# A hybrid decoder layer on eight cores: convolution weights fetched in slices, sample columns interleaved, group norm reordered

### What does this kernel compute?

```
xn = rmsnorm(x, norm1_g);  z = xn @ w_in            # 1024 -> 3*512 + 4*512 columns
b, c, h, q, k, v, g = split(z)
u = c*h;  conv_out = b * (w0*u[t-2] + w1*u[t-1] + w2*u[t])   # conv state of a sequence goes in front
q, k = rope(q), rope(k)/8                           # 8 heads of 64
o, S = retention(q, k, v, S0)                       # decayed, causal, 128-row chunks
o = (o - mean(o)) * rsqrt(var(o) + 1e-5) * ret_norm_g        # per head of 64
x1 = x + concat(conv_out, silu(g)*o) @ w_out
xn = rmsnorm(x1, norm2_g)
x2 = x1 + (silu(xn @ w_gate) * (xn @ w_up)) @ w_down         # 2816 wide
y = rmsnorm(x2, final_norm_g)                       # plus new conv and retention states
```

### Which lines change?

1. **Weights of the convolution in turn.** The weights are stored by branch (h, c, b) within a block. POOL loads block 0 as three slices, each with its own semaphore, and issues the loads of blocks 1, 2, 3 one at a time behind `rsqrt1` of tiles 2, 3, 4. The tables are loaded later, by SP behind tile 8; parameters come first on ACT's queue. The constant -0.5 is now a memset.
2. **No variance step.** `X` has a 1025th column that holds sqrt(D*eps), so ACT's sum of squares already has the eps; POOL takes the power of the sum and the factor 32 is put into the gains (three small DVE products). `var1`, `var2` and the one of the final norm are gone. The pitch of a row in `X` becomes 4,100 bytes.
3. **Convolution order.** The four 64-column items stand between the last 512-column items; projections k and v of tile 0 (now in banks 6 and 7), its rope and decayed values stand ahead of the last item; the loop's q, k, v of item 1 no longer wait for the last item. Norms of later tiles are done one item earlier (`FRONT`).
4. **Retention order.** `t1`, `t2` are doubled, so rope of q and of k don't wait for each other's sum. DVE: rope q, head sums, rope k, centring, state sum, decayed values, sum of squares, normed rows. The eps of the group norm is a 65th column of the squares, so L1154 is gone. POOL: `q_sum`, `k_sum`, `state_decay`, `rsqrt2`, then `gate_centred` (silu(g) times the centred values, in place), `gn_rsqrt`, `key_mask`, `sample_decay`. DVE's normed rows are that product times the root, broadcast. `gate_scale` and `gate_gain` are gone; `ret_norm_g` is applied by ACT, whose copy of the mixed rows becomes four scaled pieces of 128 columns. The sample state is decayed in place, so SP waits for its store before the next load.

The core of the diff:

```diff
-            for cc in range(4):
-                e.dma_start(out=CW[:, cc, :, :].rearrange("p k n -> p (k n)"), in_=cwb[cc]).then_inc(S["d_cw%d" % cc], 16)
+            for br, name in ((2, "h"), (1, "c"), (0, "b")):
+                e.dma_start(out=CW[:, 0, br, :, :].rearrange("p k n -> p (k n)"),
+                            in_=cwb[0][:, 1024 * br:1024 * br + 1024]).then_inc(S["d_cw0" + name], 16)
...
             for t in range(NC_EARLY):
                 rsqrt1(t)
+                if t >= 2:
+                    load_cw(t - 1)
...
-CONV += [(cc, c0, c0 + 512, 2) for c0 in (528, 1040, 1552) for cc in range(4)]
-CONV += [(cc, 2064, 2128, 2) for cc in range(4)]
+CONV += [(cc, c0, c0 + 512, 2) for c0 in (528, 1040) for cc in range(4)]
+
+CONV += [(cc, c0, c1, 2) for (cc, c0, c1) in ((0, 1552, 2064), (0, 2064, 2128), (1, 1552, 2064), (1, 2064, 2128),
+                                               (2, 1552, 2064), (2, 2064, 2128), (3, 2064, 2128), (3, 1552, 2064))]
...
-FRONT = {2: 5, 3: 6, 4: 7, 5: 8, 7: 9, 8: 10, 9: 11, 10: 12, 11: 13, 12: 14, 13: 15, 14: 16, 15: 17}
+FRONT = {1: 5, 2: 6, 4: 7, 5: 8, 6: 9, 7: 10, 8: 11, 9: 12, 10: 13, 11: 14, 12: 15, 13: 16, 14: 17}
...
+                if k == NCONV - 1:
+
+                    w.wait_ge("dve_xt1", 18)
+                    project(0, 6, 1, "pe_k")
+                    project(0, 7, 2, "pe_v")
...
             w.wait_ge("dve_mix", NCONV - 1)
-            project(0, 1, 1, "pe_k")
-            project(0, 2, 2, "pe_v")
-            w.wait_ge("dve_mix", NCONV)
-            w.wait_ge("dve_xt1", 18)
...
             for i in range(1, NORD):
                 q_sum(i)
+                k_sum(i)
                 if i - 1 != SIDX:
                     state_decay(i - 1)
                 if i >= 4:
                     rsqrt2(i - 3)
-                k_sum(i)
+                if i >= 2:
+                    gate_centred(i - 1)
+                    gn_rsqrt(i - 1)
                 if 0 <= i - SIDX - 1 < 8:
                     key_mask(i - SIDX - 1)
-                if i >= 2:
-                    gn_rsqrt(i - 1)
-                    gate_scale(i - 1)
-                gate_gain(i)
...
                 rope_q(i)
+                if i >= 2:
+                    head_sums(i - 1)
+                rope_k(i)
                 if i >= 2:
                     centre(i - 1)
                 if i - 1 != SIDX:
                     state_add(i - 1)
-                if i >= 4:
-                    var2(i - 3)
-                rope_k(i)
-                if i >= 2:
-                    variance(i - 1)
                 decayed_values(i)
                 if i >= 2:
+                    square_sums(i - 1)
                     normed_rows(i - 1)
...
-                e.copy(out=MIXT[:, 4:8, mcol(t):mcol(t) + n],
-                       in_=pbf(3).rearrange("p (k n) -> p k n", k=8)[:, 0:4, :n]).then_inc(S["act_mixt"], 1)
+                w.wait_ge("dve_par", 2)
+                for hp in range(4):
+                    ins = e.activation(out=MIXT[:, 4 + hp, mcol(t):mcol(t) + n],
+                                       in_=pbf(3).rearrange("p (k n) -> p k n", k=8)[:, hp, :n], func=AF.Copy,
+                                       scale=rng[:, hp:hp + 1])
+                ins.then_inc(S["act_mixt"], 1)
...
                     if c + 2 < 8:
+                        w.wait_ge("o_nrs%d" % (c % 2), 16 * (c // 2 + 1))
                         load_s0(c + 2)
```

380 lines of the change are left out of this document (189 added, 191 removed).

### Where does the old version spend its time?

One profiled execution on the slowest core, in us unless ns is written; L12 is line 12 of the kernel. 1 busy time (PEld: TensorE's weight loads), 2 busy tenths in 40 slices (PEclk: granted clock), 3 DMA queues, 4 the chain that ended last, 5 costly groups with the idle time before them and its releaser, 6 DMA issues.

```text
span 920.6 us, 13847 instructions; the slowest of 8 cores (914.2 to 920.6 us)
## 1 busy us (share of the span) xinstructions
PE 821.1 (89%) x4936; PEld 428.3 (47%) x4936; DVE 389.0 (42%) x610; ACT 244.4 (27%) x418; POOL 233.1 (25%) x269
## 2 busy tenths in 40 slices
PE   1698997898988777877999999999999999999996
PEld 0563443444444434433555555555555554444443
DVE  1464534678776776775322222222222212323232
ACT  2385632234342332342311111111111111011010
POOL 2144323355466577564000000000000000000000
PEclk9999997899999999998999999999999999999999
DMA  9839904111211235320254424343122002332311
GB/s 183 204 115 171 218 19 79 40 47 70 85 61 51 79 87 145 115 70 35 94 139 83 83 55 92 59 79 69 26 43 46 1 1 92 115 115 93 124 70 58
DMA packets 22996, 78.52 MB, mean 85 GB/s; under 512 B 2624, under 2 KB 4416, under 8 KB 22160
## 3 DMA queue, kind: packets, MB, share of 16 engines
q0 software_dynamic: 7376, 27.92, 17.8%
...
...
...
## 4 chain that ended last, share of the span: by engine, by line
PE 69%; DVE 12%; issue 7%; POOL 6%; DMA 2%; ACT 2%; DVEq 1%; POOLq 0%; SPq 0%; ACTq 0%
PE pb L870 18%; PE pb L826 17%; PE pb L830 17%; PE pb L655 6%; PE pb L627 4%; PE pb L737 4%; DMA sb_X<-xp 2%; DVE sb_wd L1100 2%; DVE sb_wd L1102 2%; POOL sb_wd L500 2%; POOL sb_gst L520 1%; POOL sb_ht L462 1%; DVE sb_X L1170 1%; POOL sb_wd L528 1%; DVE sb_ht L1066 1%
## 5 line engine op out<-in xcount | busy, mean ns | idle before, releaser
L826 PE MATMUL pb<-sb_xt,sb_gu 128*128 128x422 bf16 (+1 forms) x880 | 176.9, 344 | 3.8 <-DVE sb_wd L1229 3.8
L830 PE MATMUL pb<-sb_xt,sb_gu 128*128 128x422 bf16 (+1 forms) x880 | 176.9, 344 | 0.0
L1237 DVE TENSOR_TENSOR sb_ht<-pb,sb_sgate 128x422 bf16<-128x422 f32 (+1 forms) x110 | 65.9, 599 | 248.3 <-PE pb L830 245.8
L870 PE MATMUL pb<-sb_wd,sb_ht 128*128 128x512 bf16 (+1 forms) x748 | 161.7, 379 | 0.0
L655 PE MATMUL pb<-sb_ht,sb_xt 128*128 128x512 bf16 (+2 forms) x560 | 131.5, 389 | 4.7 <-DVE sb_X L1170 2.9
L990 ACT ACTIVATE sb_sgate<-pb 128x422 f32<-128x422 f32 (+1 forms) x110 | 57.6, 524 | 246.6 <-PE pb L826 246.5
L826 PEld LDWEIGHTS pb<-sb_xt,sb_gu 128*128 128x128 bf16 x880 | 85.6, 97 | 76.3 <-issue 5.2
L830 PEld LDWEIGHTS pb<-sb_xt,sb_gu 128*128 128x128 bf16 x880 | 85.9, 98 | 73.1 <-issue 1.6
L870 PEld LDWEIGHTS pb<-sb_wd,sb_ht 128*128 128x128 bf16 (+1 forms) x748 | 73.6, 99 | 87.9 <-issue 0.4
L627 PE MATMUL pb<-sb_xt,sb_wd 128*128 128x512 bf16 (+2 forms) x576 | 96.6, 332 | 17.5 <-DVE sb_xt L1039 12.7
L655 PEld LDWEIGHTS pb<-sb_ht,sb_xt 128*128 128x128 bf16 (+2 forms) x560 | 54.1, 100 | 68.8 <-issue 13.5
...
## 6 DMA issues: line engine op xcount, KB each, us to landing
sb_X<-xp SPq DMA_DIRECT2D x32, 512.0 KB, 5.0
yp<-sb_X SPq DMA_DIRECT2D x32, 512.0 KB, 2.6
sb_gu<-gub POOLq DMA_DIRECT2D x22, 512.0 KB, 6.2
sb_X<-yp SPq DMA_DIRECT2D x16, 512.0 KB, 3.3
sb_wd<-wdb POOLq DMA_DIRECT2D x11, 512.0 KB, 8.2
...
sb_wd<-cwb POOLq DMA_DIRECT2D x4, 768.0 KB, 21.5
...
```

Source lines behind the costliest of these rows:

```text
L826: ins = e.matmul(PB[bg][:, :c1 - c0], lhsT=GU[:, f % 3, kc, 0:128], rhs=XT[:, kc, 16 + c0:16 + c1], start=(kc == 0), stop=(kc == 7))
L830: ins = e.matmul(PB[bu][:, :c1 - c0], lhsT=GU[:, f % 3, kc, 128:256], rhs=XT[:, kc, 16 + c0:16 + c1], start=(kc == 0), stop=(kc == 7))
L870: ins = e.matmul(PB[bk][:n, :], lhsT=HT[:, f, mcol(t):mcol(t) + n], rhs=WD[:, f, cb * 512:(cb + 1) * 512], start=(f == 0), stop=(f == NFF ...
L1237: e.tensor_tensor(out=HT[:, f, c0:c1], in0=PB[gu_banks(k)[1]][:, :c1 - c0], in1=sgate[:, k % 2, :c1 - c0], op=ALU.mult).then_inc(S["dve_ht ...
```

### How fast was the old version?

| | us |
|---|---|
| three runs | 920.99, 921.84, 1025.18; median 921.84 |
| the profiled execution | 922.14 |
| its span, slowest core (core 2) | 920.6 |
| the other cores' spans | 914.2 to 919.3 |
| PE busy in the span | 821.1 |
| DVE, ACT, POOL busy | 389.0, 244.4, 233.1 |
| mean granted clock of PE, core 2 | 0.980 of full speed (2.4 GHz) |

### What did the forecast say?

Bound: DMA in the front, PE and DVE together in the loop, PE in gate and up. 922.1 less 10 (front), 9.5 (convolution), 17.5 (retention) and 0.3 (last tile) gave 885 us, range 874 to 900.

### Faster or slower?

New time over old: 0.9648, so faster.

| | before | after |
|---|---|---|
| median, four runs of each (us) | 922.32 | 889.41 (888.47 to 890.23) |
| ratio after/before, 95% interval | | 0.9648 (0.9629 to 0.9666), faster |
| profiled execution: time, span (us) | 922.1, 920.6 | 890.2, 888.4 |

The kernel is 3.5% faster; 889.4 lies in the range, 4.4 us above the forecast of 885. The later runs have other executions of the kernel before beside them (medians 920.25 to 921.12); at the ratio 0.9648 the changed kernel is 887.9 to 888.7 on that scale.

A forecast was written before the change was run, and what follows sets the result against it.

The forecast's parts named there:

- Front, -10: Start of the kernel: weights in turn bring tile 3 at 14 and PE's start to 18.3 us, 10 us saved.
- The cover of 7 to 8 us: Front: convolution weight blocks 1 to 3 land 7 to 8 us before the items that need them.
- Rival 2: Front: slower weight blocks, block 2 landing 8 us after its need, cut the gain to about 1; 894 us, chance 0.12.
- Convolution, -9.5: Convolution: earlier norms save 6.3 us and the new item order 4.7, against 1.5 for ACT; together 9.5 (6 to 11).
- the tail: Convolution from item 16's start to the loop's first q: 33.2 us in place of 37.9, 4.7 saved.
- Prompt items, -0.2: Retention loop: the k_sum wait goes but scores wait for the copy of queries and keys; 0.2 us saved per item, five items.
- Sample items, -1.6: Retention loop, bound by DVE-POOL-DVE: ropes save 1.9 us, POOL's order costs 0.3; 15.4 for 17.04, eight items, 12.8 saved.
- Item 9, -3: Retention loop: normed rows ready ahead of the 2048-wide product avoid their 5.61 us wait; 3 us saved (0 to 4).
- Items 1 to 3: Retention loop's first items: they lose waits of the same kinds as the later items, 0.7 us saved.
- Rival 1: Retention loop: the copy chain, with 0.7 us more ACT work per item, leaves a gain of 6; 896 us, chance 0.14.
- Rival 3: Tile transfers: the 4,100-byte row pitch slows them, at a factor of 8 adding 39 us; 924 us, chance 0.03.
- Rival 4: More than forecast: tile 3 at 13, normed rows never held, no slow clock in the tail; 872 us, chance 0.06.

The follow-up runs named there:

- experiments 1 to 3: Changed kernel, weight blocks 1 to 3 issued at once: 899.24 us; kernel before, block 0 in small rows: 913.54; changed kernel, block 0 whole: 894.8.
- Experiment 5: Changed kernel with each tile's norm done one convolution item later again, as before: median 901.06 us, ratio 0.9794.
- Experiment 7: Changed kernel with rope of k and its sum back in their old places on DVE and POOL: ratio 0.9647, prompt items 13.36 us.
- experiment 6: Changed kernel with ACT's copy of queries and keys moved ahead of state copies, scaling and silu: median 895.1 us, ratio 0.9633.
- experiment 11: Changed kernel with ACT's copy of queries and keys early and DVE's normed rows behind residual and masked scores: median 872.28 us, ratio 0.9471.

### Why the prediction held, and where it did not

**Front, -10: measured -9.5 on the profiled core and -7.8 in the mean.** Tile 3 at 14.9, forecast 14 with 14.8 as the plain sum of bytes; PE at 18.98, forecast 18.3. The term was right, its mechanism half. "The two streams halve each other" was not a property of two streams but of rows of 4,096 against 6,144 bytes, and with the slices' small rows the turn is not needed for tile 3 (experiments 1 to 3). That the sum came out was in part luck: it gave the turn the credit, but counted the bytes ahead of tile 3, which are the same with and without it. The mean is lower since the profiled core before was the latest of the eight (28.5 for 27.1). The cover of 7 to 8 us for the blocks held: no item waits for one. Rival 2 fell.

**Convolution, -9.5: measured -7.8 on the profiled core (115.1 for 122.9) and -7.7 in the mean.** Cut at the start of item 16 it is two stretches (means of the six cores whose trace has every matmul). The first was forecast at -4.8, that is *"Norms one item earlier remove 3.00 + 1.58 and the slow stretch of 1.7: -6.3"* and 1.5 for ACT's work; it became 6.3 shorter, 77.0 for 83.3. Experiment 5 gives the norms 4.3 of it there and 3.2 in all, as the tail takes 1.0 back.

The step that failed is the tail, *"-4.7"*: measured -1.2 (36.6 for 37.8 from item 16's start), and the pairs have no part in it, for without them the stretch is 0.9 shorter. The forecast has q at 33.2 behind item 16's start; on the profiled core it is at 36.5. It laid the chain through ACT, POOL and DVE as if it started fresh there, "first product at 3.8". DVE's timeline shows item 15's last product at 102.12 and only then item 16's first at 102.73, 5.2 behind the start at 97.53. From there each pair takes 7.6, as forecast, so item 22's last matmuls end 1.9 later than its 24.5:

```profile
102.12 0.69 DVE L1140 TENSOR_TENSOR sb_ht<-pb,sb_ht 128x512 bf16<-128x512 f32 x1 [0.17 <-DVE sb_ht L1130]
102.73 0.68 DVE L1115 TENSOR_TENSOR sb_ht<-pb,sb_ht 128x512 f32<-128x512 f32 x1
...
115.03 0.69 DVE L1140 TENSOR_TENSOR sb_ht<-pb,sb_ht 128x512 bf16<-128x512 f32 x1 [0.17 <-DVE sb_ht L1130]
...
122.61 0.69 DVE L1140 TENSOR_TENSOR sb_ht<-pb,sb_ht 128x512 bf16<-128x512 f32 x1 [0.17 <-DVE sb_ht L1130]
```

The other 1.4 are the projections of tile 0, 4.9 for 3.5: the loss of the slow clock was kept in words and not in the sum.

Where the gain came from shows in PE's windows on the two profiled cores (length, PE busy, granted clock, share of the DMA engines, GB/s; ahead of item 16 and behind it, first before, then after):

```profile
28.49:113.72 85.23, 76.40 (x497) 0.96 0.78 176
113.72:151.43 37.71, 31.09 (x216) 0.86 0.07 19
```

```profile
18.98:97.53 78.55, 74.64 (x505) 0.98 0.87 194
97.53:134.06 36.53, 29.42 (x211) 0.95 0.19 39
```

Ahead of item 16 PE's idle time fell by 4.9 us (8.8 to 3.9). Behind it the idle time grew by 0.5 (6.6 to 7.1); what fell is the busy time of the same matmuls, by 1.7, with the clock at 0.95 for 0.86. In the mean of the cores the whole stretch lost 4.4 us of idle time and 3.2 of busy time, at a clock of 0.93 to 0.96 before and 0.97 to 0.99 now. So some 40% of the gain came with the clock, which the forecast counts with 1.7 us.

**Prompt items, -0.2: measured -0.3 (14.37 for 14.68; 14.45 on the timeline, forecast 14.6).** Right with its mechanism: scores wait 1.78 us for the copy (forecast 1.7), keys' transposes for nothing, and `state_decay`, which now starts behind `k_sum` (7.3 us after q, forecast 7.1), is what makes the copy late. What the forecast did not ask is what the same item would be without the move. Experiment 7 answers: 13.36. So -0.3 is the sum of about -1.3 from all else and +1.0 from the rope. Of the -1.3 the gate's order has none; the pass over the gate, put back into the changed kernel, costs 0.06, but there the copy hides it. What it costs with the rope late wasn't tried.

**Sample items, -1.6: measured -1.9 (15.1 for 17.0).** The parts undone singly bring back 0.45 (rope), 0.1 (gate's order) and 0.4 (the pass): 0.95 of 1.9. The forecast gave the rope -1.9 and the new order on POOL +0.3. The rest shows only when several are undone together, or belongs to the variance step and the longer chain on POOL; this stays open. "The normed rows 2.3 us" was right, 2.16. But *"were they not held, sample items would be 14.6"* was wrong: freed, the items still take 15.0, with PE's wait for the copy unchanged.

**Item 9, -3: measured -0.9 (19.7 for 20.6).** "Now the rows can be ready ahead of it" failed: the 2,048-wide product starts on POOL ahead of the normed rows, which then take 4.23 us. Holding POOL for them gave 2.0 us, the product on DVE 3.3.

**Items 1 to 3 and the clock.** Of the -0.7, -0.15 came between the scores of items 1 and 3 (26.5 for 26.7 in the mean, with 24.9 to 27.7 on single cores). Not in the forecast at all: one to three of the sample items of each core, 14 in all, take 16.4 to 16.6 us for 15.0, at a mean granted clock of 0.90 where the others have 1.00, some 2.6 us per core (14 x 1.5 / 8). In these runs they come with the new idle ahead of the scores: with the copy early four are left (experiment 6), and with the rope late or both moves of experiment 11 there is none. Of the 4.4 us that the loop missed, this and item 9 are the larger part: the seven steps from the scores of item 10 to those of 17 brought 10.4, where the forecast had 12.8 for eight. Against that gate and up became 1.9 us shorter, with the clock in it at 1.000 in six cores where it was 0.991 to 0.996 before.

**Rivals.** Rival 1 named the copy chain, and it is the one that binds prompt items; its price (+0.7 per item for ACT's four pieces) did not appear. The four pieces take 1.14 us behind a wait of ACT of 3.26 in the item shown. Rival 3: reload 3.8 and store 2.8 us, no mechanism. Rival 4: none of its three parts came. The wider row of `X` has no price in DVE's work on it either: the final norm takes 1,277 to 1,289 ns in all 17 tiles, 1,285 in the median, where it was 1,284 before.
